# A hybrid decoder layer: the MLP's weight sums are made in DRAM during attention, and its summed products share PSUM banks

## The chip, the cores and the metric

One core of one Trainium2 chip runs the whole kernel. The metric is device time in microseconds (us) of one launch; each kernel was run three times, and the median is given. A hardware profile of one execution of the kernel before is read beside it.

## What is computed

One layer of a decoder trunk for 512 prompt tokens and 32 sample tokens (8 requests of 4), 544 columns in all, with one set of weights:

```python
hp = layer_norm(x_prompt, ln_in_g, ln_in_b)        # and the same for the samples
z = h @ w_in                                       # 1024 x 2816, split into three groups of heads
o_a = moba_attention(...)                          # 6 heads of 64, softmax, ALiBi, blocks of 256 keys
o_b = stick_breaking_attention(...)                # 6 heads of 64
o_c = chunk_spatial_gating(...)                    # 4 groups of 64 channels, chunks of 128
h = layer_norm(ALPHA * h + concat(o_a, o_b, o_c) @ w_out, ln1_g, ln1_b)
f = jnp.square(jax.nn.relu(h @ w_ff1)) @ w_ff2     # 1024 -> 4096 -> 1024
h = layer_norm(ALPHA * h + f, ln2_g, ln2_b)
```

## The kernel before

The program is written by hand for each engine: five instruction streams that run in order and meet at semaphores. TensorE (PE) multiplies, ScalarE (ACT), VectorE (DVE) and GpSimd (POOL) do the elementwise work, SyncE (SP) issues most DMAs. The streams' order is the order of the code.

**Precision.** Each fp32 matmul is made of three in fp32r: high part of the weight by high part of the stream, high by low, low by high. ACT makes the high part of a weight unit (a copy into an fp32r tile, `hi_part`, L862), POOL the low part (weight minus high part, `lo_part`, L755). A weight unit is 128 x 1024 fp32 (512 KB); SP loads it into one of the two slots of `w_raw` (L606) when POOL has finished with the unit that lay there (`lo_done`).

**Attention with the input projection.** From about 31 us to 205 us, PE works through 48 attention items (`n`, 6 head pairs of 8), one per 3.4 us, and fills the time between their steps with the 22 weight units of the input projection, one per 9 us. Item `n` is: scores on PE (L2039 to L2041), the row maximum on DVE (L1407, L1409), the exponential on ACT (L991), the scaling on DVE, the transposes on PE two items later, and their copy out of PSUM on ACT (`keep_turned`, L1014). Between these ACT reads the first half of each projection unit out of PSUM (`read_half`, L947 and L949), stacks queries and keys as high parts (L961, L968; DVE makes their low parts in L1386 and L1393), makes the high part of a weight unit four units ahead (`hi_unit`), and stores keys and values (L1029). The scores of item n+2 wait for the exponential of item n.

**The MLP.** 4096 hidden columns are 8 groups of 512. The first two are multiplied plainly (L2327). The other six ("rounds") use a form of Strassen's method for the upward product: for each of the two pairs of hidden tiles in a round, seven products of half size in place of eight, each of 4 k-steps by 3 passes of 272 columns (`up_product`, L2384 to L2386). Then the downward product of the group before runs plainly (`down_parts`, L2357, 8 output tiles). Before the change
- a pair's four weight sums are made on DVE from two loaded units (`s_sums`, `s_more`, L1833 to L1843);
- each of the 22 weight parts of a round (128 x 512) gets its high part on ACT (`part_high`, L1238) and its low part on POOL (L835), eleven parts ahead of PE;
- each of the seven products has a PSUM bank to itself, six banks in turn (`up_bank`); ACT copies products 0 and 1 into `kept` (L1258), and DVE forms the four outputs of a pair with seven additions (L1863 to L1882) and squares them (L1879, L1884);
- ACT and DVE split the squared tiles into high and low parts (`hidden_high`, L1246; `hidden_rest`, L1852).

Of the kernel before, what the change touches and what calls it, by code (L numbers as in the profile page):

```python
# [13 lines left out]
P = 128  # L35
# [76 lines left out]
def hybrid_layer(nc, x_prompt, x_sample, weights, cache_k_a, cache_v_a, cache_k_b, cache_v_b,  # L112
# [12 lines left out]
    rows = [P] * QT + [NS]  # L125

    with ExitStack() as ctx:
# [106 lines left out]
        rstd_d = sb("rstd_d", [P, 2, 3, P], to=ff)  # L234
        norm1 = ExitStack()
        sq = sb("sq", [P, KT, CUT], to=norm1)
# [4 lines left out]
        after_t = sb("after_t", [P, P], to=ff)  # L241
        w_raw2 = sb("w_raw2", [P, STAGE, KT * P], to=ff)
# [12 lines left out]
        s_sum = sb("s_sum", [P, 4, PART], to=up)  # L255
# [51 lines left out]
        zeroed, eps1_set = sem("zeroed"), sem("eps1_set")  # L307
# [65 lines left out]
        late_loaded = [sem(f"late_loaded{j}") for j in range(STAGE)]  # L373
        s_summed = sem("s_summed")
        part_hi, part_lo = sem("part_hi"), sem("part_lo")
# [79 lines left out]
        def keys_sem(n):  # L455

            if n >= len(K_SLOT):
                return late_loaded[n - len(K_SLOT)], 16 * PAGES
            return kp_loaded[K_SLOT[n]], 16 * PAGES * (K_SLOT[:n].count(K_SLOT[n]) + 1)
# [90 lines left out]
        def raw_at(v):  # L550

            s = (v + 2) % 4
            return w_raw[:, s, :] if s < 2 else w_raw2[:, s - 2, :]

        def raw_sem(v):

            s = (v + 2) % 4
            return (w_loaded[s], 16 * ((FF0 + 3 * FG) // 2 + v // 4 + 1)) if s < 2 else (late_loaded[s - 2], 16 * (PAGES + v // 4 + 1))

        def raw_free(v):  # L560

            t, x = divmod(v, 2 * FG)
            return PARTS * t + (PRODUCTS * (x // 2 + 1) if x < FG else 2 * PRODUCTS + 2 * (x - FG + 1))

        def part_from(i):

            t, x = divmod(i, PARTS)
            first, second = slice(0, PART), slice(PART, 2 * PART)
            if i < LAST_PART and x < 2 * PRODUCTS:
                p, q = divmod(x, PRODUCTS)  # L570
                v = 2 * FG * t + 2 * p
                if 1 <= q <= 4:
                    return s_sum[:, q - 1, :], (s_summed, 4 * (2 * t + p) + q)
                w, half = {0: (v, first), 5: (v, second), 6: (v + 1, second)}[q]
                return raw_at(w)[:, half], raw_sem(w)
            j, h = divmod(x - 2 * PRODUCTS if i < LAST_PART else x, 2)
# [2053 lines left out]
```

## Time and profile before

| | us |
|---|---|
| time, median of 3 runs (lowest, highest) | 676.64 (676.45, 677.44) |
| span of the profiled execution, first to last instruction | 675.0 |
| PE busy in that span | 665.1 |
| DVE busy | 428.8 |
| POOL busy | 409.4 |
| ACT busy | 321.7 |

The profiled execution is told by its span; its launch is not timed apart from it. The median of the runs stands 1.6 us above the span, which is what lies around the first and the last instruction. PE is busy for 99% of the span, at the full granted clock of TensorE until the last 15 us. A busy PE says only that some matmul was in flight; whether it waited is read from its list of waits and from the starts of its rows.

### The profile page before, as it was taken

The page shows a single profiled execution, that of the slowest core. Times are in us where ns is not written, and L with a number is a line of the kernel's source. Part 1 is how long each engine was busy: PE and PEld are TensorE (multiplying, and loading weights), DVE is VectorE, ACT ScalarE, POOL GpSimd, SP SyncE. Part 2 cuts the span into 40 slices and gives each one's busy share as a digit, 9 for nine tenths or more (in the row PEclk, how much of TensorE's full clock was granted, in tenths as well). Part 3 has the DMA queues.
Part 4 walks back from the last instruction along what each step waited for, and adds up shares of the span by engine and source line. Part 5 has one row for each costly group of instructions (what it writes and reads, how often), then busy time and mean ns, then how long its engine had stood idle before and what let it go on. Part 6 is the DMA issues. An engine that isn't in the chain of part 4 may idle for free.

```text
span 675.0 us, 14063 instructions
## 1 busy us (share of the span) xinstructions
PE 665.1 (99%) x5515; PEld 641.0 (95%) x5515; DVE 428.8 (64%) x798; ACT 321.7 (48%) x640; POOL 409.4 (61%) x502
## 2 busy tenths in 40 slices
PE   8999999999999999999999999999999999999996
PEld 5999999999998689999999999999999999999995
DVE  7746656576663745769986674754937747546246
ACT  6767665777665523546444423325234243252122
POOL 4555233343364325314879987958959779688417
PEclk9999999999999999999999999999999999999998
DMA  6353231232439833311421412412214125125003
GB/s 237 116 181 108 90 95 50 77 103 79 141 104 322 290 101 123 94 33 45 175 94 63 134 62 75 170 65 96 93 63 156 38 73 174 63 95 157 1 1 133
DMA packets 34007, 73.66 MB, mean 109 GB/s; under 512 B 3989, under 2 KB 19381, under 8 KB 33943
## 3 DMA queue, kind: packets, MB, share of 16 engines
q1 hardware_dynamic: 26822, 68.88, 30.9%
q10 hardware_dynamic: 6864, 3.90, 2.0%
q8 instruction: 44, 0.72, 0.4%
q14 instruction: 21, 0.16, 0.1%
q0 software_dynamic: 256, 0.00, 0.0%
HBM read 67.16 MB, written 5.60 MB: 108 GB/s over the span
## 4 chain that ended last, share of the span: by engine, by line
PE 90%; DVE 3%; DMA 2%; ACT 2%; POOL 1%; issue 1%; SPq 0%; ACTq 0%; DVEq 0%
PE acc L1958 26%; PE acc L2357 21%; PE acc L2327 7%; PE s_bank L2386 3%; PE s_bank L2385 3%; PE s_bank L2384 3%; PE o_bank L2068 2%; PE acc L2386 2%; PE acc L2385 2%; PE acc L2384 2%; PE acc L2345 1%; PE acc L2344 1%; PE acc L2346 1%; DMA w_raw<-weights 1%; PE t_bank L2054 1%
## 5 line engine op out<-in xcount | busy, mean ns | idle before, releaser
L755 POOL TENSOR_TENSOR w_lo<-w_raw,w_hi 128x256 fp32r<-128x256 f32 x144 | 123.4, 889 | 153.9 <-ACT w_hi L862 153.9
L835 POOL TENSOR_TENSOR w_lo<-w_raw,w_hi 128x256 fp32r<-128x256 f32 x142 | 119.1, 874 | 33.0 <-ACT w_hi L1238 33.0
L1958 PE MATMUL acc<-h_hi,w_hi 128*128 128x288 f32 (+1 forms) x416 | 128.8, 310 | 0.9 <-DVE h_lo L1332 0.4
L1958 PE MATMUL acc<-h_lo,w_hi 128*128 128x288 f32 (+1 forms) x416 | 119.7, 288 | 0.0
L1958 PE MATMUL acc<-h_hi,w_lo 128*128 128x288 f32 (+1 forms) x416 | 119.6, 288 | 0.0
L1238 ACT ACTIVATE w_hi<-w_raw 128x512 fp32r<-128x512 f32 x71 | 43.9, 629 | 84.7 <-PE acc L2357 54.6
L1958 PEld LDWEIGHTS acc<-h_hi,w_hi 128*128 128x128 f32 x416 | 78.7, 189 | 3.2 <-DVE h_lo L1332 1.6
L2357 PE MATMUL acc<-m_hi,w_hi 128*128 128x256 f32 (+1 forms) x384 | 79.1, 287 | 0.0
L2357 PE MATMUL acc<-m_hi,w_lo 128*128 128x256 f32 (+1 forms) x384 | 79.1, 287 | 0.0
L2357 PE MATMUL acc<-m_lo,w_hi 128*128 128x256 f32 (+1 forms) x384 | 79.0, 287 | 0.0
L1958 PEld LDWEIGHTS acc<-h_lo,w_hi 128*128 128x128 f32 x416 | 78.7, 189 | 0.3
L1958 PEld LDWEIGHTS acc<-h_hi,w_lo 128*128 128x128 f32 x416 | 78.2, 188 | 0.0
L1891 DVE TENSOR_TENSOR res<-res,acc 128x256 f32<-128x256 f32 x96 | 37.5, 432 | 54.7 <-PE acc L2357 54.7
L2357 PEld LDWEIGHTS acc<-m_lo,w_hi 128*128 128x128 f32 x384 | 61.7, 188 | 0.0
L2357 PEld LDWEIGHTS acc<-m_hi,w_hi 128*128 128x128 f32 x384 | 61.4, 188 | 0.0
L2357 PEld LDWEIGHTS acc<-m_hi,w_lo 128*128 128x128 f32 x384 | 61.4, 188 | 0.0
L835 POOL TENSOR_TENSOR w_lo<-s_sum,w_hi 128x256 fp32r<-128x256 f32 x60 | 45.6, 792 | 16.1 <-ACT w_hi L1238 16.1
L862 ACT ACTIVATE w_hi<-w_raw 128x1024 fp32r<-128x1024 f32 x36 | 38.1, 1058 | 19.4 <-PE acc L1958 10.2
L1238 ACT ACTIVATE w_hi<-s_sum 128x512 fp32r<-128x512 f32 x30 | 18.4, 627 | 39.2 <-PE acc L2357 31.3
L835 POOL TENSOR_TENSOR more_lo<-w_raw,more_hi 128x256 fp32r<-128x256 f32 x42 | 36.8, 906 | 0.0
L1386 DVE TENSOR_TENSOR q_st<-z_q,q_st 64x256 fp32r<-64x256 f32 x48 | 22.5, 469 | 22.0 <-ACT q_st L961 20.9
L835 POOL TENSOR_TENSOR more_lo<-s_sum,more_hi 128x256 fp32r<-128x256 f32 x36 | 32.2, 924 | 3.6 <-ACT more_hi L1238 3.6
(398 smaller groups left out, 1858.8 us busy)
## 6 DMA issues: line engine op xcount, KB each, us to landing
w_raw<-weights SPq DMA_DIRECT2D x94, 512.0 KB, 3.5
k_t<-cache_k_a SPq DMA_DIRECT2D x16, 192.0 KB, 3.7
k_t<-cache_k_b SPq DMA_DIRECT2D x16, 192.0 KB, 3.9
v_pg<-cache_v_a SPq DMA_DIRECT2D x8, 192.0 KB, 4.0
v_pg<-cache_v_b SPq DMA_DIRECT2D x8, 192.0 KB, 4.3
k_t<-cache_v_b SPq DMA_DIRECT2D x8, 192.0 KB, 4.5
y_prompt<-y_n SPq DMA_DIRECT2D x6, 256.0 KB, 2.2
xin<-x_prompt SPq DMA_DIRECT2D x4, 256.0 KB, 3.7
```

The source lines that it names most:

```text
L755: op = pool.tensor_tensor(w_lo[:, slot, part], w_raw[:, stage, part], w_hi[:, slot, part].bitcast(F32), ALU.subtract)
L835: op = pool.tensor_tensor(lo[:, cols], src[:, cols], hi[:, cols].bitcast(F32), ALU.subtract)
L862: act.activation(w_hi[:, slot, :], w_raw[:, stage, :], ACT.Copy).then_inc(hi_done, 1)
L1238: act.activation(part_at(i)[0], src, ACT.Copy).then_inc(part_hi, 1)
L1386: dve.tensor_tensor(q_st[OWN[1 - (h ^ order)], h, order, cols], z, hi, ALU.subtract).then_inc(q_stack_lo, 1)
L1891: dve.tensor_tensor(res[:, m, halves(hf)], res[:, m, halves(hf)], acc[:, 2 * (m % 2) + hf, 0:WIDE[hf]], ALU.add).then_inc(acc_dve, 1)
L1958: mm = pe.matmul(out, w[:, slot, cols(k)], x[:, ks[k], halves(hf)], start=(fresh and k == 0 and pas == 0), stop=last)
L2327: mm = pe.matmul(acc[:, at + hf, 0:WIDE[hf]], (w_hi, w_hi, w_lo)[pas][:, slot, cols(k)], (hi, lo, hi)[pas][:, ks[k], halves(hf)], start=(k ...
L2357: mm = pe.matmul(acc[:, at + hf, 0:WIDE[hf]], (whi, whi, wlo)[pas][:, cols], (m_hi, m_lo, m_hi)[pas][:, FG * par + f, halves(hf)], start=( ...
L2384: pe.matmul(out, whi[:, w], hi, start=(k == 0), stop=False)
L2385: pe.matmul(out, whi[:, w], lo, start=False, stop=False)
L2386: mm = pe.matmul(out, wlo[:, w], hi, start=False, stop=(k == KT // 2 - 1))
```

## The change

1. **Sums in DRAM.** A new DRAM tensor `block_sums` (6 rounds x 4 sums x 128 x 2 x 512 fp32, 12.6 MB) holds the four weight sums of both pairs of a round. Each sum of a round is made by a plain DRAM-to-DRAM copy of 512 KB that ACT issues (`copy_sum`) and an accumulating DMA of 512 KB that POOL issues (`add_sum`). There are 24 copies and 24 additions. ACT waits for copy n-1 to land before it issues copy n. POOL waits for copy n and for addition n-1 before it issues addition n. The copies stand in ACT's stream from the first projection unit to item 32, the additions in POOL's between the low parts of units 5 to 20.
2. **Blocks.** In the rounds SP loads blocks of 128 x 512 (256 KB), 7 for a pair and 8 for a downward group, into two sets of buffers; DVE's weight sums are gone.
3. **Low parts.** DVE makes those of even place in a pair or group (12 of 22 in a round), POOL the others.
4. **PSUM.** Products 0, 2, 4 and 6 of a pair accumulate in one bank, 1 and 5 in a second, 3 has a third; two sets of three banks take turns. ACT copies out the partial results after products 0, 1 and 2; the signs of some operands are turned so that DVE has three additions left; ACT reads the last result with a Relu. A product that goes on in a bank waits for the copy of what stands in it.

```diff
+    block_sums = nc.dram_tensor("block_sums", (ROUNDS, 4, P, 2, PART), F32, kind="Internal").ap()
...
+        ADD_ORDER = (0, 2, 1, 3)
...
-        def up_bank(x):
+        def up_bank(n, x):
+            banks = ((s_bank[0][:, 0:EVEN], s_bank[1][:, 0:EVEN], t_bank[:, 0:EVEN]),
+                     (o_bank[:, 0:EVEN], acc[:, 2, 0:EVEN], acc[:, 3, 0:EVEN]))[n % 2]
+            return banks[(0, 1, 0, 2, 0, 1, 0)[x]]
...
+            def load_block(it, x):
+                sp.dma_start(block_at(it, x), block_source(it, x)).then_inc(block_loaded[it % 2][x], 16)
...
+                for it in range(2, ITEMS_FF):
+                    if is_up(it) and it % 3 == 0:
+                        sp.wait_ge(sum_added, 16 * 4 * (it // 3 + 1))
+                    for x in range(7 if is_up(it) else 8):
+                        sp.wait_ge(*lo_count(first_part(it - 2) + min(x, 6)))
+                        load_block(it, x)
...
+            def add_sum(n):
+                if n >= 4 * ROUNDS:
+                    return
+                t, j = n // 4, ADD_ORDER[n % 4]
+                pool.wait_ge(sum_copied, 16 * (n + 1))
+                if n:
+                    pool.wait_ge(sum_added, 16 * n)
+                pool.dma_start(block_sums[t, j], sum_addend(t, j), accum_op=ALU.add, max_dma_last_dim=8192).then_inc(sum_added, 16)
...
                 lo_part(u % RING, u % STAGE, u)
+                if 5 <= u < 21:
+                    for _ in range(2 if u % 2 else 1):
+                        add_sum(added)
+                        added += 1
...
+            def copy_sum(n):
+                if n >= 4 * ROUNDS:
+                    return
+                t, j = n // 4, ADD_ORDER[n % 4]
+                if n:
+                    act.wait_ge(sum_copied, 16 * n)
+                act.dma_start(block_sums[t, j], sum_start(t, j)).then_inc(sum_copied, 16)
+
             read_half(0)
+            copy_sum(0)
             read_half(1)
             stack_q_hi(0, 0)
             stack_k_hi(0)
+            copy_sum(1)
             hi_unit(RING)
...
                 if 2 <= n < ITEMS + 2:
                     keep_turned(n - 2)
+                if n % 3 != 1:
+                    copy_sum(2 + n // 3 * 2 + (n % 3) // 2)
...
+                        for x in range(PRODUCTS):
+                            act.wait_ge(half_done, HALF0 + STEPS * t + PRODUCTS * p + x + 1)
+                            if x < 3:
+                                act.activation(kept[:, p, x, :], up_bank(n, x), ACT.Copy).then_inc(up_kept, 1)
+                            if x == 6:
+                                act.wait_ge(hid_lo_done, FG * STRASSEN + 2 * n)
+                                act.activation(hid[:, 1, LEFT], up_bank(n, x), ACT.Relu, scale=-1.0).then_inc(up_kept, 1)
...
+            def part_rest(i):
+                if i >= ALL_PARTS or not by_dve(i):
+                    return
+                hi, lo = part_at(i)
+                dve.wait_ge(part_hi, i + 1)
+                dve.tensor_tensor(lo, block_at(*item_of(i)), hi.bitcast(F32), ALU.subtract).then_inc(part_lo_dve, 1)
...
+                            if x in (2, 4):
+                                pe.wait_ge(up_kept, 4 * n + x // 2 * 2 - 1)
+                            if x == 5:
+                                pe.wait_ge(norm1_hi, 2 * KT + 6)
+                            if x == 6:
+                                pe.wait_ge(up_added, 3 * n + 2)
+                            up_product(n, x, i)
```

The streams around the new DMAs. ACT at the start of attention before the change (the first rows that read the projection; `waits` names the semaphores that a row waits for):

```order
L947 ACTIVATE z_q<-acc 128x256 [waits half_done]
L949 ACTIVATE z_kv<-acc 128x256 [waits half_done]
L961 ACTIVATE q_st<-z_q 64x256 [waits acc_dve,acc_act]
L961 ACTIVATE q_st<-z_q 64x256 x3
L968 ACTIVATE m_hi<-z_kv 64x512 [waits acc_dve,acc_act]
L968 ACTIVATE m_hi<-z_kv 64x512
L862 ACTIVATE w_hi<-w_raw 128x1024 [waits w_loaded0,half_done]
```

ACT at the same place after the change:

```order
L1000 ACTIVATE z_q<-acc 128x256 [waits half_done]
L1030 DMA block_sums<-weights 256x1x512
L1002 ACTIVATE z_kv<-acc 128x256 [waits half_done]
L1014 ACTIVATE q_st<-z_q 64x256 [waits acc_dve,acc_act]
L1014 ACTIVATE q_st<-z_q 64x256 x3
L1021 ACTIVATE m_hi<-z_kv 64x512 [waits acc_dve,acc_act]
L1021 ACTIVATE m_hi<-z_kv 64x512
L1030 DMA block_sums<-weights 256x1x512 [waits sum_copied]
L915 ACTIVATE w_hi<-w_raw 128x1024 [waits w_loaded0,half_done]
```

Copies 0 and 1 now stand ahead of the high part of unit 4, and copy 1 waits there for copy 0 to land.

ACT at items 5 to 7 after the change (`prob` is the exponential, `prob_t` the copy of the transposes, `m_lo` the stacked keys of the next head pair; before the change the rows are the same without the two DMAs):

```order
L1055 ACTIVATE prob,rsum<-s_bank,nmx 128x384 [waits pt_ready,max_ready]
L1078 ACTIVATE prob_t<-acc 128x256 [waits pt_ready]
L1030 DMA block_sums<-weights 256x1x512 [waits sum_copied]
L915 ACTIVATE w_hi<-w_raw 128x1024 [waits w_loaded0,half_done]
L1055 ACTIVATE prob,rsum<-s_bank,nmx 128x512 [waits pt_ready,max_ready]
L1078 ACTIVATE prob_t<-t_bank 128x384 [waits pt_ready]
L1030 DMA block_sums<-weights 256x1x512 [waits sum_copied]
L1002 ACTIVATE z_kv<-acc 128x256 [waits half_done]
L1021 ACTIVATE m_lo<-z_kv 64x512 [waits acc_dve,acc_act]
L1021 ACTIVATE m_lo<-z_kv 64x512
L1055 ACTIVATE prob,rsum<-s_bank,nmx 128x512 [waits pt_ready,max_ready]
```

Copies 5 and 6 stand one item apart, and the second waits for the first ahead of the stacked keys.

POOL after the change, from the low part of unit 5 to that of unit 7 (before, only the `w_lo` rows stood there):

```order
L790 TENSOR_TENSOR w_lo<-w_raw,w_hi 128x256 [waits hi_done]
L790 TENSOR_TENSOR w_lo<-w_raw,w_hi 128x256 x3
L838 DMA block_sums<-weights 256x1x512 [waits sum_copied]
L838 DMA block_sums<-weights 256x1x512 [waits sum_added,sum_copied]
L790 TENSOR_TENSOR w_lo<-w_raw,w_hi 128x256 [waits hi_done]
L790 TENSOR_TENSOR w_lo<-w_raw,w_hi 128x256 x3
L838 DMA block_sums<-block_sums 64x2048 [waits sum_added,sum_copied]
L790 TENSOR_TENSOR w_lo<-w_raw,w_hi 128x256 [waits hi_done]
```

After each odd unit two additions stand together, and the second waits for the first to land.

## Rows read from the trace of the kernel before

**Rows 1.** Stretches: length, busy us (instructions) by engine, TensorE clock, DMA share, GB/s.
```profile
60.00:88.00 28.00, 28.00 (x242) 27.32 (x241) 17.14 (x48) 17.79 (x44) 11.38 (x18) 1.00 0.24 76
...
366.50:640.00 273.50, 273.50 (x2185) 273.50 (x2184) 165.43 (x273) 100.44 (x179) 220.30 (x272) 1.00 0.29 96
```
**Rows 2.** PE's timeline, first matmuls of two products in a row: start us, us.
```profile
411.38 0.29 PE L2384 MATMUL s_bank<-h_hi,more_hi 128*128 128x272 f32 x1
...
412.88 0.29 PE L2384 MATMUL s_bank<-t_hi,more_hi 128*128 128x272 f32 x1
```
**Rows 3.** ACT's timeline in a round: start us, us, what; idle before and what ended it.
```profile
413.14 0.40 ACT L1258 ACTIVATE kept<-s_bank 128x272 f32<-128x272 f32 x1 [0.40 <-PE s_bank L2386]
...
423.69 0.40 ACT L1258 ACTIVATE kept<-s_bank 128x272 f32<-128x272 f32 x1 [0.89 <-PE s_bank L2386]
...
425.88 0.63 ACT L1238 ACTIVATE w_hi<-w_raw 128x512 fp32r<-128x512 f32 x1
```
**Rows 4.** ACT's timeline at the start of attention.
```profile
31.39 0.39 ACT L947 ACTIVATE z_q<-acc 128x256 f32<-128x256 f32 x1 [1.08 <-PE acc L1958]
...
35.09 1.06 ACT L862 ACTIVATE w_hi<-w_raw 128x1024 fp32r<-128x1024 f32 x1
...
43.27 1.06 ACT L862 ACTIVATE w_hi<-w_raw 128x1024 fp32r<-128x1024 f32 x1 [1.88 <-DMA w_raw<-weights]
...
49.64 0.19 ACT L991 ACTIVATION_READ_ACCUMULATOR prob<-s_bank,nmx 128x1 f32 x1
```
**Rows 5.** POOL's timeline at the same place.
```profile
36.23 2.81 POOL L755 TENSOR_TENSOR w_lo<-w_raw,w_hi 128x256 fp32r<-128x256 f32 x4 [7.46 <-ACT w_hi L862]
```
**Rows 6.** PE's timeline: the first score matmuls of items 4, 7 and 8.
```profile
49.89 0.45 PE L2039 MATMUL s_bank<-dist_r,sid_r 128*128 128x384 f32 x1
...
59.34 0.40 PE L2039 MATMUL s_bank<-dist_r,sid_r 128*128 128x512 f32 x1
...
62.76 0.22 PE L2039 MATMUL s_bank<-dist_r,sid_r 128*128 128x128 f32 x1
```
**Rows 7.** ACT's timeline: the rows after which copies 3 to 6 would stand.
```profile
49.73 0.27 ACT L1014 ACTIVATE prob_t<-t_bank 128x128 f32<-128x128 f32 x1
...
51.29 0.28 ACT L1014 ACTIVATE prob_t<-acc 128x128 f32<-128x128 f32 x1
...
56.67 0.19 ACT L991 ACTIVATION_READ_ACCUMULATOR prob<-s_bank,nmx 128x1 f32 x1
56.76 0.37 ACT L1014 ACTIVATE prob_t<-acc 128x256 f32<-128x256 f32 x1
...
58.63 0.50 ACT L1014 ACTIVATE prob_t<-t_bank 128x384 f32<-128x384 f32 x1
```
**Rows 8.** ACT's timeline: the rows after which copies 13 and 14, 21 and 22 would stand.
```profile
99.31 0.60 ACT L1014 ACTIVATE prob_t<-acc 128x512 f32<-128x512 f32 x1 [0.45 <-ACT v_tok L1027]
...
101.35 0.28 ACT L1014 ACTIVATE prob_t<-t_bank 128x128 f32<-128x128 f32 x1 [0.71 <-PE t_bank L2054]
...
137.90 0.38 ACT L1014 ACTIVATE prob_t<-acc 128x256 f32<-128x256 f32 x1 [0.18 <-PE acc L2054]
...
140.94 0.49 ACT L1014 ACTIVATE prob_t<-t_bank 128x384 f32<-128x384 f32 x1
```
**Rows 9.** DVE's timeline: the low parts of the stacked keys of item 8.
```profile
59.93 2.14 DVE L1393 TENSOR_TENSOR m_lo<-z_kv,m_lo 64x512 fp32r<-64x512 f32 x2 [1.55 <-ACT m_lo L968]
```
**Rows 10.** Line 606 from 30 to 180 us: 18 weight loads of 512 KB.
```profile
L606 SPq DMA_DIRECT2D w_raw<-weights x18: 327/328/339, 39.1 to 178.2; - x18
...
DMA to landing us min/median/max: 3.4/3.5/5.7
```
**Rows 11.** DMA issues from 39 to 50 us: what, issuer, count, KB, us to landing.
```profile
v_a_prompt<-v_tok ACTq DMA_DIRECT2D x1, 256.0 KB, 8.1
```
**Rows 12.** The page, SP's queue over the span: packets, MB, share of 16 DMA engines.
```profile
q1 hardware_dynamic: 26822, 68.88, 30.9%
```
**Rows 13.** Tile `wbd`: POOL's own small DMAs, ns to issue one (min, median, max).
```profile
L808 POOL DMA_DIRECT2D wbd<-w_spatial x8: 570/572/708, 217.5 to 221.6; - x8
```

More of the change, by code:

```diff
@@ L565, in part_from @@
-        def part_from(i):
-            t, x = divmod(i, PARTS)
-            first, second = slice(0, PART), slice(PART, 2 * PART)
[L569 to L576, printed above, removed]
-            v = 2 * FG * t + (FG if i < LAST_PART else 0) + j
-            return raw_at(v)[:, (first, second)[h]], raw_sem(v)
@@ new lines, in block_sem, with sum_start, sum_addend @@
+        def block_sem(it, x):
+            pages = 2 * PAGES if it % 2 else PAGES * (K_SLOT.count(x) + (x < 2))
+            used = sum(1 for k in range(it % 2, it, 2) if x < 7 or not is_up(k))
+            return block_loaded[it % 2][x], 16 * (pages + used + 1)
+        ADD_ORDER = (0, 2, 1, 3)
+        def sum_start(t, j):
+            return round_blocks(t, (1, 0, 0, 0)[j], (0, 0, 0, 1)[j])
+        def sum_addend(t, j):
+            if j in (1, 3):
+                return block_sums[t, {1: 0, 3: 1}[j]]
+            return round_blocks(t, 1, {0: 1, 2: 0}[j])
@@ new lines, in round_blocks, with by_dve, lo_count @@
+        def round_blocks(t, unit, half):
+            u = FF0 + 3 * FG + 2 * FG * t + unit
+            return weights[u:u + 3:2, :, PART * half:PART * (half + 1)].rearrange("u p c -> p u c")
+        def by_dve(i):
+            return item_of(i)[1] % 2 == 0
+        def lo_count(i):
+            return (part_lo_dve if by_dve(i) else part_lo), sum(by_dve(k) == by_dve(i) for k in range(i + 1))
+        def up_bank(n, x):
+            banks = ((s_bank[0][:, 0:EVEN], s_bank[1][:, 0:EVEN], t_bank[:, 0:EVEN]),
+                     (o_bank[:, 0:EVEN], acc[:, 2, 0:EVEN], acc[:, 3, 0:EVEN]))[n % 2]
+            return banks[(0, 1, 0, 2, 0, 1, 0)[x]]
@@ L1222, in segment @@
                     t_high(3, t_sum0, h_hi[:, 0:KT // 2, RIGHT])
+                    for part in (h_hi, h_lo):
+                        act.activation(part[:, KT // 2:KT, RIGHT], part[:, KT // 2:KT, RIGHT].bitcast(F32), ACT.Copy,
+                                       scale=-1.0).then_inc(norm1_hi, 1)
                     for i in range(1, len(W_AT)):
@@ L1881, in rounds @@
[L1881 to L1887 removed]
+                        step = HALF0 + STEPS * t + PRODUCTS * p
@@ L2383, in up_product @@
                     w = slice(P * k, P * (k + 1))
[L2384 to L2386 removed]
+                    pe.matmul(out, whi[:, w], hi, start=(k == 0 and q in (0, 1, 3)), stop=False,
+                              skip_group_check=q not in (0, 1, 3))
+                    pe.matmul(out, whi[:, w], lo, start=False, stop=False, skip_group_check=q not in (0, 1, 3))
+                    mm = pe.matmul(out, wlo[:, w], hi, start=False, stop=(k == KT // 2 - 1),
+                                   skip_group_check=q not in (0, 1, 3))
                 mm.then_inc(half_done, 1)
```

276 lines of the change are left out of this document (131 added, 145 removed).

## The prediction

> **What bounds the kernel now.** Read first the stretches of busy time, then PE's own rows. In the six rounds PE is busy for all of 273.5 us, at the full clock [rows 1]. Twelve matmuls of one product take 412.88 - 411.38 = 1.50 us [rows 2], and a product starts right behind the one before. The list of PE's waits, asked for the rounds alone, is empty. DVE is busy for 165 and POOL for 220 of these 273.5 us, so both have idle time of their own [rows 1]. PE bounds the rounds, by the number of its matmuls. In attention PE is as full (28.00 of 28.00 us [rows 1]), but there it lives on what ACT and DVE hand over, and how early they do so differs from item to item.
>
> **The change, part by part.**
>
> *PSUM, low parts, weight sums on DVE: 0.* The number of matmuls and their columns stay. DVE loses four sums a pair and four of seven additions, POOL loses 12 of 22 low parts a round. PE waits for none of these now, so none of it shortens the rounds. The cover of the work that DVE gains is its own idle time. Without it a late low part would stop PE for as long as it is late.
>
> *New waits of PE inside a pair: 0.* Product 2 goes on in the bank of product 0 and must wait for ACT's copy. That copy starts at 413.14, 0.26 after the next product's first matmul, and takes 0.40 us [rows 2, 3], so it ends at 413.54. Product 2 starts at 412.88 + 1.50 = 414.38, so 0.84 us are spare. In the second pair of a round ACT also has two hidden tiles and two parts to do behind the copy at 423.69. In today's order these end at 425.88 + 0.63 = 426.51 [rows 3]. Product 2 is readable at 423.69 + 3.01 = 426.70, so its copy is not late and has the same 0.84 us. For product 6 DVE reads PSUM in one step, with the same spare.
>
> *Loads in the rounds: 0.* A round loads 22 blocks of 256 KB in place of 8 units of 512 KB, 1.4 times the bytes, at a DMA share of 0.29 [rows 1]. A block is asked for some twelve products (18 us) before it is needed.
>
> *The copies and additions in attention: this is the price.* They write 12.6 MB twice. SP's queue moves 68.88 MB in 30.9% of 675 us [rows 12], 330 GB/s while it moves. At that pace the copies take 38 us of all 16 DMA engines. The additions take 38 us if an operand more costs nothing and 76 us if it counts in full. The window is about 130 us, from 32 to 165. So 0.24 of a share [rows 1] becomes 0.24 + 76/130 = 0.83, or 0.24 + 114/130 = 1.12, which is more than there is. The DMA engines go from a quarter busy to nearly full. Call L the time of one copy from issue to landing. The trace has no DRAM-to-DRAM copy. The nearest rows are weight loads of the same 512 KB, 3.5 us in the median and 5.7 for the slowest, issued at 47 us while the DMA engines were full [rows 10]. A store of half the size from ACT's queue took 8.1 us there [rows 11]. Below, the bound is 3.4 us, the fastest load. I take the middle between the two loads, **L = 4.6**, since most copies will share the engines with an addition, and keep 3.5 and 5.7 as ends, with 8.1 behind them.
>
> *Term A, the start of attention.* Here a chain without slack runs today: ACT's high part of unit 4 at 35.09, POOL's low part from 36.23 to 39.04, the load of unit 6 into the slot that it frees (issued at 39.06), ACT's high part of unit 6 at 43.27 after 1.88 us of waiting for that load, and, in ACT's order behind it, the exponential of item 2, over at 49.83 [rows 4, 5, 10]. PE starts the scores of item 4 at 49.89 [rows 6]. Whatever delays unit 4 arrives at PE in full. Ahead of it now stand the issues of copies 0 and 1. SP's cost 0.33 us each [rows 10]; between 0, where ACT's engine is still at work on the row before, and 0.7 for both. Take 0.4. Copy 1 waits for copy 0: issued at 31.8, landing at 31.8 + L, against 35.09. Copy 0 finds the DMA engines almost free, so 3.5 to 4 us and a wait of 0.2 to 0.7. Take 0.5. The load of unit 6 then meets copies 1 and 2: 4.1 us today, 5.7 at worst, so 0 to 1.6. Take 1.0. **A = 1.9** (0.2 to 3.0).
>
> *Term B, copies one item apart.* Ten times a copy waits in ACT's stream for one issued an item earlier. The first pair would stand after the rows that end at 50.00 and 51.57, the second at 57.13 and 59.13 [rows 7]. ACT, and all behind it, stops for L less that distance. Behind copy 4 stand the stacked queries and the exponential of item 5, over at 56.86, and PE asks for it at 59.34 [rows 6, 7]: 2.5 us spare. Behind copy 6 stand the stacked keys, whose low parts DVE ends at 62.07 [rows 9]. PE's scores of item 8 read them at 62.76 [rows 6]: 0.7 us spare. So copy 4 costs 4.6 - 1.57 - 2.5 = 0.5 and copy 6 costs 4.6 - 2.0 - 0.7 = 1.9. Two other pairs are as tight: 101.63 - 99.91 = 1.72 and 141.43 - 138.28 = 3.15 [rows 8]. The first stands ahead of exponentials (spare 2.5), the second ahead of stacked keys (0.7): 0.4 and 0.8. The other six stand further apart and fall within 2.5 us. **B = 3.6** at L = 4.6. At 3.5 it is 0.8 (copy 6 alone), at 5.7 it is 1.6 + 3.0 + 1.5 + 1.9 = 8.0.
>
> *Sum.* 0 in the MLP, 1.9 + 3.6 = 5.5 in attention. Against the profiled execution that is a span of 675.0 + 5.5 = 680.5. The median of the runs stands 1.6 above the span, so 676.6 + 5.5 = **682.1 us**.
>
> The Trainium skill has a price for such a transfer: DMA: Bandwidth & Descriptors, Anatomy of one DMA, fits 2.0 us plus bytes over 436 GB/s, an estimate of 3.2 us for 512 KB. It is fitted for GpSimd's queue with the engines to itself, and the loads here take 3.4 at the least, so the rows speak a little against it. By it A would be 0 to 0.7 and B 0.5, and the time at most 677.8.
>
> **Rivals.**
>
> 1. *Not slower: the copies land in time.* ACT goes on issuing while its engine works, copy 0 lands before ACT comes back at 35.09, and no copy is over 3.5 us. Then A = 0.2, B = 0.8, the time is 677.6. It decides at L = 3.7, above which copy 6 and the load of unit 6 together pass 0.2%. For it: the loads' median of 3.5. Against: these ran at a quarter of the DMA engines. By that page of the Trainium skill, with its 3.2 us, this rival comes true. Chance 0.19.
> 2. *Much slower: POOL becomes the bound.* After an odd unit POOL waits for one addition to land before it issues the next, and only then comes to the next low part. In two units (18.2 us) it has two low parts of 2.8 [rows 5], three issues of 0.57 [rows 13] and small copies, about 8 us, so a landing of up to 10 us fits. At 12 us each of eight such pairs is 2 us late, 16 us in all. The loads have some 6 us in hand, so 10 us come on top of the sum: 692. For it: full DMA engines. Against: an addition moves at most twice a copy's bytes, 2 x 4.6. Chance 0.12.
> 3. *The bank waits bite.* If ACT's or DVE's reads come 0.2 us past their 0.84 us of spare, at three products in 12 pairs, 7 us come on top: 689. Against: ACT is busy for 100 of 273.5 us in the rounds. Chance 0.05.
> 4. *Faster.* Only if matmuls grow shorter with less traffic beside them, since PE has nothing else to give: 675. Chance 0.03; it covers also that some idle time before the rounds closes.
>
> **How the numbers follow.** The forecast (L between 3.7 and 6) has 0.61. With rivals 2 and 3 all of it is slower: 0.78. Same is 0.19, faster 0.03; 0.2%, 1.4 us, is about what a measurement of this kernel can tell from no change. For the range, low is rival 1 with A at its lower end and half of B: 676.8. High is A and B at L = 5.7, 676.6 + 3.0 + 8.0 = 687.6, and some way towards rival 2, so 690. Beyond are most of rival 2, half of rival 4 and the upper part of rival 3, under 0.2.
>
> **What would show it.** In the profile after: PE waits for ACT's exponentials and for stacked keys between 49 and 160 us, 3 to 8 us in all; ACT idle with a landing of `block_sums` behind it, mostly at copies 4, 6, 14 and 22; the load of unit 6 issued a microsecond or more later; a DMA share of 0.8 or more from 40 to 160 us; copies landing in 4 to 6 us. The rounds still take 273.5 us less the start that they share with the group before, with no wait of PE. It is wrong if copies land in under 3.7 us, if PE shows no wait in attention, if PE waits in the rounds, or if the rounds grow shorter.

## Result and profile after

The changed kernel takes **715.94 us** (median of 4 runs, 715.09 to 716.74) against 677.0 us (676.45 to 677.44) for the kernel before on the same chip: a ratio of 1.0579, interval 1.0564 to 1.0594. It is slower by 38.9 us, seven times what was forecast (5.5 us), and outside the range.

Start with the stretches of busy time of the kernel after; columns as in [rows 1]. The second row is the same 273.5 us of rounds, 37.5 us later.

```profile
60.00:88.00 28.00, 25.39 (x198) 23.99 (x198) 19.60 (x41) 14.91 (x36) 12.72 (x19) 0.89 0.93 238
404.00:677.50 273.50, 273.50 (x2186) 273.50 (x2184) 144.03 (x255) 106.35 (x203) 104.24 (x128) 1.00 0.37 120
```

In the rounds nothing has happened to PE: 273.5 us full, 2186 matmuls for 2185, full clock. POOL fell from 220.3 to 104.2 us there, DVE from 165.4 to 144.0, and neither bought anything. The whole loss lies in attention, which ends some 38 us later. The DMA share there is 0.93 where it was 0.24, as forecast (0.83 to 1.12).

The span grew by 713.3 - 675.0 = 38.3 us. PE's busy time grew by 677.7 - 665.1 = 12.6 us with the same number of matmuls, its idle time by 35.6 - 9.9 = 25.7 us. Stretches of 2 us tell why the busy time grew (a DMA share a little over 1, as in these rows, is read as full):

```profile
54.00:56.00 2.00, 1.14 (x9) 0.90 (x7) 0.00 (x0) 0.00 (x0) 1.52 (x3) 1.00 1.08 398
56.00:58.00 2.00, 0.00 (x0) 0.00 (x0) 0.00 (x0) 0.12 (x1) 2.00 (x4) 1.00 1.03 205
58.00:60.00 2.00, 1.60 (x11) 1.63 (x12) 0.55 (x2) 1.95 (x7) 0.30 (x1) 0.81 0.95 176
60.00:62.00 2.00, 2.00 (x8) 1.71 (x8) 1.87 (x6) 0.67 (x3) 0.59 (x2) 0.50 1.03 382
```

PE has nothing to do for 3.3 us, up to 58.4. It starts again at the full level, and from 59.2 on its clock is at 0.50, the 1.2 GHz level. The same matmul of 256 columns shows both levels:

```profile
58.95 0.28 PE L2007 MATMUL acc<-h_lo,w_hi 128*128 128x256 f32 x1
...
59.98 0.41 PE L2007 MATMUL acc<-h_lo,w_hi 128*128 128x256 f32 x1
```

Such matmuls start 0.12 us apart at the full level and 0.21 us apart at the lower one. This wait of PE is so paid twice, once as idle time and once as slow matmuls behind it. From 30 us to the end, busy time times the missing part of the clock, added up over stretches of 1 us, comes to 12.1 us, and in the kernel before to nothing. That accounts for the 12.6 us of grown busy time. No term of the prediction had this.

PE's own waits from 30 to 235 us add up to 25.8 us; before the change it was 0.3. The longest four (us in total, times, longest):

```profile
PE t_bank L2103 <- DVE prob L1490: 6.3, 2, 4.0
PE acc L2103 <- DVE prob L1505: 4.7, 1, 4.7
PE s_bank L2092 <- ACT prob L1058: 4.4, 1, 4.4
PE acc L2007 <- POOL w_lo L790: 3.3, 1, 3.3
```

Now the engines that PE waited for. ACT's waits from 30 to 215 us, and POOL's from 30 to 235 us:

```profile
ACT w_hi L915 <- DMA block_sums<-weights: 14.2, 5, 4.8
ACT z_kv L1002 <- DMA block_sums<-weights: 13.3, 3, 6.0
ACT m_hi L1100 <- DMA block_sums<-weights: 7.8, 2, 4.9
ACT q_st L1014 <- DMA block_sums<-weights: 3.3, 2, 1.7
...
POOL block_sums L838 <- DMA block_sums<-weights: 65.3, 14, 10.2
POOL block_sums L838 <- DMA block_sums<-block_sums: 30.2, 7, 6.0
POOL w_lo L790 <- ACT w_hi L915: 19.0, 4, 8.8
```

With a fifth line of 1.6 us (`z_q`, queries of the next pair) ACT stood 40.2 us behind landings of copies, thirteen times. POOL stood 95.5 us behind landings, at 21 of 24 additions, and had lost its own reserve: in the same stretch it waited for ACT's high parts for 19.0 us, where it was 109.4 us before. Which transfers POOL stood behind is read from those who waited for ACT's copies and for POOL's own additions:

```profile
  POOL block_sums L838: 47.4, 12
...
  POOL block_sums L838: 48.1, 9
```

Half of POOL's waits (the first row) are for the copy that an addition needs, and half (the second) for the addition before. So a late ACT also holds POOL. The lengths of the transfers (issue in ns, first and last issue in us, then landing):

```profile
L1030 ACTq DMA_DIRECT2D block_sums<-weights x24: 548/549/672, 31.4 to 187.6; - x24
...
DMA to landing us min/median/max: 4.0/6.0/10.4
```

```profile
L838 POOL DMA_DIRECT2D block_sums<-weights x12: 1046/1052/1247, 43.1 to 200.0; - x12
L838 POOL DMA_DIRECT2D block_sums<-block_sums x12: 769/798/815, 61.4 to 215.9; - x12
...
DMA to landing us min/median/max: 5.2/6.5/10.8
```

A copy lands in 6.0 us in the median, not 4.6, and the slowest in 10.4. Both timelines show what that does. ACT's around copies 1 to 4:

```profile
35.42 0.55 ACTq L1030 DMA_DIRECT2D block_sums<-weights  x1
36.40 1.06 ACT L915 ACTIVATE w_hi<-w_raw 128x1024 fp32r<-128x1024 f32 x1 [0.97 <-DMA block_sums<-weights]
...
44.02 1.06 ACT L915 ACTIVATE w_hi<-w_raw 128x1024 fp32r<-128x1024 f32 x1 [2.63 <-DMA w_raw<-weights]
...
49.56 0.55 ACTq L1030 DMA_DIRECT2D block_sums<-weights  x1
...
51.62 0.27 ACT L1078 ACTIVATE prob_t<-acc 128x128 f32<-128x128 f32 x1
57.28 0.55 ACTq L1030 DMA_DIRECT2D block_sums<-weights  x1
57.88 0.38 ACT L1002 ACTIVATE z_kv<-acc 128x256 f32<-128x256 f32 x1 [5.99 <-DMA block_sums<-weights]
```

Copy 3 took 7.7 us, copy 4 could not be issued before, and everything behind it in ACT's stream stood for 5.99 us. POOL's timeline from 43 us on:

```profile
43.06 1.25 POOL L838 DMA_DIRECT2D block_sums<-weights  x1
54.48 1.05 POOL L838 DMA_DIRECT2D block_sums<-weights  x1 [10.16 <-DMA block_sums<-weights]
55.09 3.21 POOL L790 TENSOR_TENSOR w_lo<-w_raw,w_hi 128x256 fp32r<-128x256 f32 x4
61.41 0.81 POOL L838 DMA_DIRECT2D block_sums<-block_sums  x1 [3.11 <-DMA block_sums<-weights]
61.98 3.02 POOL L790 TENSOR_TENSOR w_lo<-w_raw,w_hi 128x256 fp32r<-128x256 f32 x4
67.35 0.79 POOL L838 DMA_DIRECT2D block_sums<-block_sums  x1 [2.36 <-DMA block_sums<-block_sums]
73.21 1.09 POOL L838 DMA_DIRECT2D block_sums<-weights  x1 [5.07 <-DMA block_sums<-block_sums]
```

The addition that stands alone behind an even unit waits too (61.41): only a low part of 3 us lies between it and the addition before.

The theories. **1:** ACT's stream stops behind landings of copies. **2:** POOL's stream stops behind landings of additions and holds up low parts and so the weight loads. **3:** traffic alone. A fourth came up later. Five runs leave out a part of the work (`e1` to `e4` and `e14`: some or all of the weight sums); the others compute everything. Differences below are to the kernel before on the same chip.

### The profile page after: what moved, and what is told of

It reads as the page before. It is cut to its first block, busy times and chain, and to the rows that moved or that the text cites. A ratio compares the mean times of both kernels' runs of the same rounds, so it can differ in the third digit from the quotient of the medians.

```text
span 713.3 us, 14055 instructions
## 1 busy us (share of the span) xinstructions
PE 677.7 (95%) x5515; PEld 651.0 (91%) x5515; DVE 414.8 (58%) x778; ACT 329.2 (46%) x666; POOL 304.4 (43%) x374
## 4 chain that ended last, share of the span: by engine, by line
PE 75%; DMA 13%; DVE 6%; ACT 3%; issue 2%; ACTq 1%; POOL 0%; SPq 0%; DVEq 0%
PE acc L2406 20%; PE acc L2007 18%; DMA block_sums<-weights 12%; PE acc L2376 7%; PE s_bank L2437 3%; PE s_bank L2438 3%; PE s_bank L2435 3%; DVE q_st L1458 2%; PE o_bank L2437 2%; PE o_bank L2438 2%; PE o_bank L2435 2%; PE acc L2438 1%; PE acc L2437 1%; PE acc L2435 1%; PE acc L2394 1%
## 5 line engine op out<-in xcount | busy, mean ns | idle before, releaser
L790 POOL TENSOR_TENSOR w_lo<-w_raw,w_hi 128x256 fp32r<-128x256 f32 x144 | 122.3, 948 | 77.5 <-ACT w_hi L915 77.5
L2007 PE MATMUL acc<-h_hi,w_hi 128*128 128x288 f32 (+1 forms) x416 | 132.5, 318 | 4.5 <-POOL w_lo L790 3.3
L2007 PEld LDWEIGHTS acc<-h_hi,w_hi 128*128 128x128 f32 x416 | 82.1, 197 | 7.0 <-POOL w_lo L790 3.5
L915 ACT ACTIVATE w_hi<-w_raw 128x1024 fp32r<-128x1024 f32 x36 | 38.1, 1058 | 35.6 <-DMA block_sums<-weights 14.2
L887 POOL TENSOR_TENSOR w_lo<-raw_a,w_hi 128x256 fp32r<-128x256 f32 x32 | 26.3, 843 | 57.0 <-ACT w_hi L1307 57.0
L887 POOL TENSOR_TENSOR w_lo<-raw_b,w_hi 128x256 fp32r<-128x256 f32 x30 | 24.8, 848 | 55.6 <-ACT w_hi L1307 55.6
L1458 DVE TENSOR_TENSOR q_st<-z_q,q_st 64x256 fp32r<-64x256 f32 x48 | 27.5, 574 | 32.5 <-ACT q_st L1014 31.3
L1307 ACT ACTIVATE w_hi<-raw_a 128x512 fp32r<-128x512 f32 x28 | 17.0, 628 | 51.4 <-PE acc L2406 44.3
L1307 ACT ACTIVATE w_hi<-raw_b 128x512 fp32r<-128x512 f32 x27 | 16.4, 629 | 49.0 <-PE acc L2406 34.6
L838 POOL DMA_DIRECT2D block_sums<-block_sums x12 | 9.6, 798 | 52.5 <-DMA block_sums<-weights 35.5
L838 POOL DMA_DIRECT2D block_sums<-weights x12 | 12.9, 1073 | 43.0 <-DMA block_sums<-weights 29.8
```

Of the source, the lines that this page charges most:

```text
L790: op = pool.tensor_tensor(w_lo[:, slot, part], w_raw[:, stage, part], w_hi[:, slot, part].bitcast(F32), ALU.subtract)
L887: op = pool.tensor_tensor(lo[:, cols], src[:, cols], hi[:, cols].bitcast(F32), ALU.subtract)
L915: act.activation(w_hi[:, slot, :], w_raw[:, stage, :], ACT.Copy).then_inc(hi_done, 1)
L1307: act.activation(part_at(i)[0], block_at(it, x), ACT.Copy).then_inc(part_hi, 1)
L1458: dve.tensor_tensor(q_st[OWN[1 - (h ^ order)], h, order, cols], z, hi, ALU.subtract).then_inc(q_stack_lo, 1)
L2007: mm = pe.matmul(out, w[:, slot, cols(k)], x[:, ks[k], halves(hf)], start=(fresh and k == 0 and pas == 0), stop=last)
```

## Experiments

### The MLP alone, and the copies alone

`e1_no_sums`: no copies, no additions.

```diff
-                return block_sums[it // 3, SUMS.index(x), :, it % 3, :]
+                return weights[FF0 + 3 * FG + 2 * FG * (it // 3) + 2 * (it % 3) + x % 2][:, (first, second)[x // 4]]
...
-            copy_sum(0)
...
-                if 5 <= u < 21:
-                    for _ in range(2 if u % 2 else 1):
-                        add_sum(added)
```

> The changed MLP alone: no copies and no additions in attention, and where a block of sums was read a half of a weight unit is read instead (the weight sums are left out). If everything was lost in attention to the copies and additions, attention takes again what it took before, and the time is 676 to 678 us. If the PSUM sharing, the split low parts or the 22 block loads a round cost something of their own, the time stays above 680 us, with PE idle after 366 us.

Measured 676.48 us, ratio 0.9995 (0.9985 to 1.0004). The zeros for the MLP part hold, within 0.15% on either side. This also bounds what the change could ever bring: even with the sums for nothing there is at most 0.15%, 1 us, to gain.

`e2_copies_wait`: the copies with their waits, no additions (the first and the third piece of the diff above).

> The copies as in the change, each waiting in ACT's stream for the landing of the one before; no additions, and no sums read (left out). Theory 1 (ACT's stream stops behind landings): most of the loss stays, though copies land earlier with half the traffic, in 4 to 5 us: 683 to 700 us, ACT idle behind landings by 10 to 25 us. Theory 2 (POOL's waits hold the low parts and the weight loads): nearly nothing is left, 677 to 680 us. Theory 3 (traffic alone): the copies are a good third of it, 680 to 690 us, with or without the waits.

Measured 686.43 us, 1.0134 (1.0117 to 1.0151), +9.6 us. Copies landed in 3.8, 4.3 and 6.9 us (least, median, most). ACT's waits for them:

```profile
ACT z_kv L995 <- DMA block_sums<-weights: 9.5, 3, 5.2
ACT w_hi L908 <- DMA block_sums<-weights: 4.7, 3, 2.5
ACT m_hi L1093 <- DMA block_sums<-weights: 2.0, 1, 2.0
ACT q_st L1007 <- DMA block_sums<-weights: 0.9, 1, 0.9
```

17.1 us of waits cost 9.6 us.

`e3_copies_free`: the same bytes, but copy n waits for copy n - 10.

```diff
-                if n:
-                    act.wait_ge(sum_copied, 16 * n)
-                act.dma_start(block_sums[t, j], sum_start(t, j)).then_inc(sum_copied, 16)
+                done = sum_copied[n % 10]
+                if n >= 10:
+                    act.wait_ge(done, 16 * (n // 10 + (n % 10 > 2)))
+                act.dma_start(block_sums[t, j], sum_start(t, j)).then_inc(done, 16)
```

> As the run before, but a copy waits only for the landing of the tenth before it, so ACT never stops for one. Theory 1: 677 to 679 us. Theory 2: 677 to 680, as with the waits. Theory 3: the same 680 to 690 us as with the waits.

Measured 677.14 us, 1.0006 (0.9996 to 1.0016), though a copy landed in 4.8 us in the median, later than with the waits. For the copies theory 1 holds: 12.6 MB cost nothing that these runs can tell (at most 0.16%), the wait costs all.

`e14_half_copies`: `e2_copies_wait` with copies of 256 KB.

```diff
-                act.dma_start(block_sums[t, j], sum_start(t, j)).then_inc(sum_copied, 16)
+                act.dma_start(block_sums[t, j][:, :, 0:PART // 2], sum_start(t, j)[:, :, 0:PART // 2]).then_inc(sum_copied, 16)
```

> As the run with copies that wait and no additions (686.4 us), but each copy moves half of the columns, 256 KB (the sums are left out). If what the copies cost is the landing past the distance of an item, as in term B: landings near 3 us in the median, few waits of ACT, 677 to 680 us. If each issue and wait costs something of its own whatever the landing: 683 us or more.

Measured 679.95 us, 1.0053 (1.0037 to 1.0069), +3.4 us. Landings 2.9, 3.1 and 5.4 us, ACT's waits 3.1 us in three places. The cost falls with the landing, not with the count of copies.

### The additions, and both waits by turns

`e5_no_act_wait`: the whole change, with the edit of `e3_copies_free`.

> The whole change, copies and additions, but a copy waits only for the landing of the tenth before it. Theory 1 (ACT's stream): most of the 39 us goes, 678 to 690 us, and ACT is nowhere idle behind a landing of a sum. Theory 2 (POOL): 705 to 716 us, POOL idle behind additions by 80 us or more. Theory 3 (traffic): 700 to 716 us, with weight loads landing in over 5 us in the median and ACT idle behind them.

Measured 710.78 us (705.58 to 715.86), 1.0494 (1.0425 to 1.0564). ACT never stops for a sum any more, and 33.9 of 38.9 us remain: theory 1 as the whole cause falls. Waits from 30 to 235 us:

```profile
POOL block_sums L838 <- DMA block_sums<-weights: 58.4, 12, 10.8
POOL block_sums L838 <- DMA block_sums<-block_sums: 44.4, 11, 7.8
...
ACT w_hi L915 <- DMA w_raw<-weights: 38.3, 11, 7.5
```

POOL is held for 102.8 us, all of it behind its own additions, its low parts come late, so weight units are loaded late, and ACT's place behind the copies is taken by 38.3 us behind weight loads. These landed in 4.9 us in the median, close to the 5 us that theory 3 named, so this run alone doesn't tell theories 2 and 3 apart; `e6_both_free` does.

`e4_adds_only`: two copies, and 24 additions into one block that copy 0 fills, each behind the one before.

```diff
-                pool.wait_ge(sum_copied, 16 * (n + 1))
+                pool.wait_ge(sum_copied, 16 * 2)
...
-                pool.dma_start(block_sums[t, j], sum_addend(t, j), accum_op=ALU.add, max_dma_last_dim=8192).then_inc(sum_added, 16)
+                addend = block_sums[0, 2] if j in (1, 3) else sum_addend(t, j)
+                pool.dma_start(block_sums[0, 0], addend, accum_op=ALU.add, max_dma_last_dim=8192).then_inc(sum_added, 16)
```

> The additions alone, each waiting in POOL's stream for the landing of the one before, as in the change: 24 of them into one block that copy 0 fills, with copies 0 and 1 only (the sums are left out). Theory 2 (POOL's stream stops behind landings, and with it the low parts and the weight loads): most of the loss stays although the copies' traffic is gone: 690 to 712 us, POOL idle behind additions by 60 to 100 us in attention, ACT idle behind weight loads. Theory 3 (traffic of copies and additions together): with two thirds of the traffic or less, 677 to 690 us, and less POOL idle time. If additions land in under 5 us without the copies beside them: about 680 us.

Measured 697.02 us, 1.0305 (1.0278 to 1.0332), +20.1 us. Additions landed in 6.5 us (an addend from the weights) and 5.4 us (from a block of sums), in the median, without the copies beside them. POOL waited 82.4 us, ACT 18.1 us behind weight loads. That is theory 2's number. That it is the wait and not the additions' own bytes follows only with `e6_both_free` and `e13_spread`.

`e6_both_free`: neither engine stops for the sum before. Copy n waits for copy n - 7, addition n for copy n, for addition n - 4 and for the sum that it needs.

```diff
+        SUM_ORDER = [(t, j) for g in range(0, ROUNDS, 3) for j in (0, 2, 1, 3) for t in range(g, g + 3)]
...
-                pool.wait_ge(sum_copied, 16 * (n + 1))
-                if n:
-                    pool.wait_ge(sum_added, 16 * n)
+                pool.wait_ge(*copied(n))
+                if n >= 4:
+                    pool.wait_ge(*summed(n - 4))
+                if j == 3:
+                    pool.wait_ge(*summed(n - 3))
```

> The whole change with all copies and additions in the same window, but no engine stops for the one before: a copy waits for the seventh before it, an addition for the fourth before it and for the sum that it needs, three before it (three rounds taken together). Theory 2 with theory 1: nothing is left but traffic, 677 to 682 us, POOL idle behind landings of sums by under 10 us. Theory 3 (traffic): 695 to 712 us, with PE waiting in attention as in the change, and additions or weight loads landing in 8 us or more.

Measured 687.1 us, 1.0155 (1.0138 to 1.0172): 29 of 39 us are gone, yet 5 us more remain than theories 1 and 2 allowed. POOL never waited for an addition, but 21.3 us, four times, for a copy that an addition needed, where under 10 was expected. Most of the rest lies in one place. Stretches of 4 us:

```profile
58.00:62.00 4.00, 4.00 (x31) 3.86 (x31) 1.25 (x5) 0.10 (x1) 0.00 (x0) 1.00 1.08 318
62.00:66.00 4.00, 1.87 (x15) 1.63 (x13) 0.00 (x0) 1.86 (x4) 1.04 (x1) 1.00 1.03 409
66.00:70.00 4.00, 1.17 (x5) 1.21 (x6) 2.84 (x7) 2.36 (x7) 2.89 (x6) 0.54 1.08 252
```

From 120 to 180 us PE is full at a DMA share of 0.84 to 1.06, so traffic as such doesn't stop it. But from 30 to 80 us, where keys, constants, copies, additions and weights all wanted the DMA engines, the six weight loads took 7.3 us in the median. The chain that ended last passes through the slowest of them, issued right behind POOL's low part, and PE waits for what ACT does behind it (start and us):

```profile
47.67 16.39 DMA w_raw<-weights
```

`e7_pool_free`: the same, but each copy waits for the one before again.

```diff
-                if n >= 7:
-                    act.wait_ge(*copied(n - 7))
+                if n >= 1:
+                    act.wait_ge(*copied(n - 1))
```

> As the run before, but each copy waits again in ACT's stream for the landing of the one before. Theory 2 with theory 1: what the copies' waits cost by themselves, 686 us as with the copies alone, up to 695 since copies land later beside additions. If ACT's and POOL's waits only cost in turn (the later of the two counts), and traffic is the rest: 700 us or more.

Measured 716.6 us, 1.0594 (1.0577 to 1.0612), as slow as the change itself. My 686 to 695 was wrong: copies that run beside additions which no longer wait land later, up to 13.1 us, and ACT stops for them. POOL never waits for an addition here (only 24.0 us, four times, for copies), so the loss is ACT's:

```profile
ACT z_kv L1010 <- DMA block_sums<-weights: 19.8, 3, 11.3
ACT w_hi L923 <- DMA block_sums<-weights: 12.0, 4, 5.2
```

So the four cases, both waits as in the change or loosened (the two with POOL loosened also take the sums of three rounds together, and POOL still waits there for the copy that it adds to):

| | POOL waits for each | POOL free |
|---|---|---|
| ACT waits for each | 715.9 | 716.6 |
| ACT free | 710.8 | 687.1 |

Either wait alone is enough for 34 to 40 us. Taking away one gives 5 us or nothing, taking away both gives 29.

### Where the rest stands

`e8_one_add_a_unit`: ACT free, POOL waits, but one addition a unit.

```diff
-                if 5 <= u < 21:
-                    for _ in range(2 if u % 2 else 1):
+                for _ in range(2 if u >= 24 else 1):
```

> Copies free as in the run without ACT's waits. POOL still waits for the addition before, but issues one addition behind each low part of attention (two behind the last two) where the change issues two and one by turns. Theory 2: an addition has 9 us from one unit to the next, a landing of 5 to 8 us fits, and POOL's idle time costs little: 677 to 686 us. Theory 3 (traffic): the same bytes in about the same time, 700 us or more.

Measured 701.13 us, 1.0365 (1.0348 to 1.0383). That is the number of theory 3, but not its picture. From 120 to 230 us PE is full, at a DMA share of up to 1.08: an addition a unit fits. Some 8 us of PE's idle time lie between 50 and 120 us, where `e6_both_free` lost its time too; what they come from was not separated. And the last additions, two behind each of the last two units, hold POOL while the samples' keys are loaded. POOL's small loads of `w_spatial` and the `wsp` rows behind them come late (to 252.19), and PE starts the matmuls that read `wsp` at 252.29, after 9.34 us:

```profile
230.00:240.00 10.00, 8.64 (x109) 5.92 (x109) 7.60 (x11) 7.92 (x14) 1.77 (x3) 1.00 1.09 314
240.00:250.00 10.00, 2.94 (x24) 0.61 (x24) 0.00 (x0) 0.65 (x2) 4.86 (x9) 0.76 1.09 345
```

`e11_both_free_later`: `e6_both_free` with the first addition behind unit 10, two a unit to unit 17.

```diff
-                if 5 <= u < 21:
-                    for _ in range(2 if u % 2 else 1):
+                if u >= 10:
+                    for _ in range(2 if u < 18 else 1):
```

> As the run in which neither engine waits for the sum before (687 us), but POOL issues its first addition behind unit 10 instead of unit 5, some 45 us later, two a unit up to unit 17. There the whole loss stood between 55 and 85 us, where one weight load took 16 us beside keys, copies and additions. If it is this start alone: 676 to 680 us. If it is traffic of attention as a whole: 685 us or more.

Measured 681.71 us, 1.0075 (1.0057 to 1.0093): half of the rest goes with the later start. POOL's waits for copies are gone with it (0.7 us in all), so the two are not separated. The profile shows PE idle for 2.2 us between 220 and 240 us, where the samples' keys and values are loaded and the last additions run.

`e9_adds_late`: copies free, the additions after attention.

```diff
+                add_sum(u - IN_UNITS - RING)
...
+                add_sum(4 + u - FF0)
...
+                    if i % PARTS in (1, 7, 13, 19):
+                        add_sum(8 + 4 * (i // PARTS) + i % PARTS // 6)
```

> All copies and all additions, but the copies wait only for the tenth before, and POOL issues the additions after attention: one behind each low part of the output projection and of the first MLP group, then four a round, two rounds ahead of their use. If the loss belongs to attention, where PE lives on what ACT, DVE and POOL hand over in time, and 12.6 MB more of traffic costs nothing elsewhere: 676 to 679 us, PE full in the rounds. If additions cost wherever they are (traffic, or DVE held up behind them): 682 us or more, with PE waits in the rounds for low parts.

Measured 686.7 us, 1.0141 (1.0111 to 1.0172), the second number. But the rounds stayed full; the loss is theory 2 again in another place: POOL waits between the low parts of the output projection, which PE needs at once. PE's waits from 235 to 300 us:

```profile
PE acc L2199 <- POOL wo_lo L864: 6.7, 2, 3.4
```

Behind it the clock stands at 0.83 from 260 to 280 us.

`e13_spread`: copy n waits for copy n - 7; twelve additions, one behind each of units 10 to 21, with the waits of `e6_both_free`; the other twelve four a round, each waiting for the one before.

```diff
+                if 10 <= u < 22:
+                    add_sum(u - 10)
...
+                    if i % PARTS in (1, 7, 13, 19):
+                        add_sum(12 + 4 * (i // PARTS) + i % PARTS // 6)
```

> All the bytes of the change, placed elsewhere: copies wait only for the seventh before; twelve additions one behind each of units 10 to 21, each waiting only for the fourth before and the sum it needs; the other twelve four a round in rounds 0 to 2. If the bytes themselves cost nothing and the loss was the engines' waits and the two places where additions met other loads (the start, and the sample keys and values after attention): 676 to 678.5 us, no difference to the kernel before. If 12.6 MB more of traffic costs 5 us wherever it is put: 681 us or more.

Measured 678.27 us, 1.0024 (1.0015 to 1.0034): +1.8 us for the whole work of the change, with every byte and every issue. What is left for theory 3, placed like this, is 1.0 to 2.3 us. It beats the change by some 37 us but not the kernel before. The first run says that no placing of these sums can bring more than 1 us here.

### A fourth theory: DVE held up behind additions

In the change single DVE instructions last up to 3.5 us that take 0.3 to 0.7 otherwise. DVE's row beside POOL's second row from 61.41 above:

```profile
62.07 3.15 DVE L1490 TENSOR_SCALAR prob<-prob,rinv 128x384 f32<-128x384 f32 x1
```

POOL issues the addition at 61.41 and at once runs the four instructions of a low part, 61.98 to 65.00; DVE's instruction ends when they have ended. PE then waits for these probabilities (L2103 behind DVE L1490, 2.3 us). Two runs made each of POOL's four instructions wait for the one before: `e10_one_add_stepwise` on the kernel with one addition a unit, `e12_change_stepwise` on the change itself.

```diff
+                    if a < KT * P - 2 * P:
+                        op.then_inc(lo_step, 1)
+                        steps.append(1)
+                        pool.wait_ge(lo_step, len(steps))
```

> As the run with one addition a unit (701 us; copies free, here each waits for the seventh before), but each of the four POOL instructions of a low part of a weight unit waits for the one before, so that they can't follow each other without a gap. Theory 4: an addition that POOL issues right ahead of a low part lets its four instructions run without a gap, and a DVE instruction that comes then stands until the fourth has ended, 3 to 4 us; this is what the run with one addition a unit lost. Then DVE shows no instruction held up by over 0.9 us, and the time falls by 5 to 15 us, to 686 to 696 us. If the loss there was traffic or POOL's own waits, it stays at 699 to 703 us.

> The change as it is, but the four POOL instructions of a low part step by step as above. Theory 4 as a third cause that adds up: DVE's seven instructions held up, 15 us in all, are gone, and the time falls to 700 to 712 us. If the waits of ACT and POOL alone set the time, DVE's delays lie beside them: 714 to 718 us.

Measured 702.03 us, 1.0380 (1.0355 to 1.0406), and 718.04 us, 1.0597 (1.0568 to 1.0627). The longest of the same group is 1.2 us in the first, and in the second the long ones are gone (the group of the change, L1490, then of `e12_change_stepwise`, L1497; ns, least, median, most), and the time has not fallen:

```profile
L1490 DVE TENSOR_SCALAR prob<-prob,rinv x24: 285/450/3462, 42.0 to 142.7; 128x128 f32<-128x128 f32 x6, 128x256 f32<-128x256 f32 x6, 128x384 f32<-128x384 f32 x6, 128x512 f32<-128x512 f32 x6
```

```profile
L1497 DVE TENSOR_SCALAR prob<-prob,rinv x24: 286/420/846, 43.0 to 145.6; 128x128 f32<-128x128 f32 x6, 128x256 f32<-128x256 f32 x6, 128x384 f32<-128x384 f32 x6, 128x512 f32<-128x512 f32 x6
```

The forecast of theory 4 fails in both: these delays lay beside the waits of ACT and POOL. The test isn't pure, since a low part in steps takes 3.6 us in the median for 3.1 and POOL is what is short; how much the delays would cost without those waits stays open.

## Why the prediction was wrong, by its steps

- **The MLP part, 0:** right. No wait of PE in the rounds, and 0.9995 for the MLP alone.
- **The place and the sign:** right. All of the loss is in attention, PE waits for what ACT, DVE and POOL hand over, and ACT stands at copies 4, 6, 14 and 22 as listed. But it stands at nine others too.
- **Term A, 1.9 us:** too large. Copy 1 makes ACT wait 0.97 us (0.5 was taken), the low part's place moves by 1.3 us, and the load of unit 6 is issued at 40.37 for 39.06. The high part of unit 6 starts at 44.02 for 43.27 [rows 4], 0.75 us later.
- **Term B, 3.6 us, is one step that failed.** Its L was taken from weight loads at 4.6 us; it is 6.0, and the slowest 10.4. The weight loads themselves went from 3.5 in the median to 5.2 between 30 and 215 us. The Trainium skill's fit (DMA: Bandwidth & Descriptors, Anatomy of one DMA), made for GpSimd's queue, gives an estimate of 3.2 us; no copy of 512 KB landed in under 3.8 in any of these runs, so the measurement decides against it. But the formula is short as well: at L = 4.3, with the copies alone, it gives B = 0.2 + 1.6 + 0.1 + 0.5 = 2.4 us, 4.3 with A, and it was 9.6. Spare time was put in afresh at each copy, and one L was used for all, while single waits of ACT reach 5.2 us there and single landings 6.9. Which of the two weighs more was not separated.
- **The additions at 0 is the other, and the larger one.** Rival 2 had the right mechanism and the wrong point: "a landing of up to 10 us fits", since one landing per two units was counted. POOL waited at 21 of 24 additions. No term had that an addition also waits for its copy: 47.4 of POOL's 95.5 us. Worked out again from `e5_no_act_wait`: two low parts of 3.1, three issues of 0.95, 102.8 / 8 = 12.9 us of waits and some 0.8 us of small copies make 22.8 us for two units that have 18.2, so 4.6 us late, 37 us in eight pairs (estimate); measured 33.9. That run's 24 issues, from 42.6 to 216.3 us, stand 7.6 us apart, which gives the same 22.7 us for three. This is bookkeeping with the waits of the slowed run, not a forecast. For the additions alone, with 82.4 / 8 = 10.3 us of waits, the same sum gives 16 us; measured 20.1. The first addition with a landing of 10.8 us made POOL wait 10.16.
- **The sum.** The terms were added as if independent. They are not: alone the copies cost 9.6 us and the additions 20.1, together 38.9. Copies and additions lengthen each other's landing, an addition waits for its copy, and whichever engine still waits takes the loss over.
- **PE's waits:** 3 to 8 us were forecast for attention; 25.8 came. The largest share, 14.1 us, is for probabilities that DVE had still to finish, one step behind the exponentials that the forecast named.
- **The clock:** 12.6 of the 38.3 us are matmuls at the lower level behind a wait of PE. No step had it.
- **Traffic:** a DMA share of 0.83 to 1.12 was forecast and 0.93 came. By itself the traffic costs 1.0 to 2.3 us when the waits are loosened and the bytes keep away from the start of attention and from the samples' loads, with half of the additions in the rounds (`e13_spread`).

## What to carry to other kernels

An engine's wait for a transfer is a wait for everything behind it in that engine's order: price it by the slow tail of landings under the load that the change itself makes, count every wait of a cycle against that engine's reserve, and use each piece of spare time once. If two engines wait on each other's traffic, loosen both waits before judging either: here each alone kept 34 to 40 us. And run the ideal first, without the new work (676.48 us for 676.85): it would have told before anything else that there was nothing to win.

## What the hardware showed unexpectedly

- A DRAM-to-DRAM copy of 512 KB lands in 3.8 us at the least, in 4.3 and 4.8 in the median without accumulating transfers beside it, in 6.0 in the change and 8.6 in `e6_both_free`. An accumulating one takes 5.4 and 6.5 us in the median without the copies, by its addend.
- POOL needs 1.05 us to issue an accumulating transfer whose addend comes from the weights and 0.80 us for one from a block of sums; ACT 0.55 us for a plain copy.
- DVE can stand for a whole run of POOL instructions. The Trainium skill (SBUF — State Buffer, Who interferes with whom) says that a DVE instruction of this kind (`tensor_scalar` can be one) and a GpSimd instruction exclude each other for the length of one instruction, whichever issued first. Here it lasted longer: POOL's instructions of a low part take 0.95 us in the mean in the change, and DVE's stood for 3.15 us, until the fourth had ended. In the change the scaling was held up only where the low part came right behind an addition; in the kernel before the longest of that group of DVE's took 0.72 us.
